# A third weight slot, a second early branch tile, moved silu steps, in-order copies on another engine, and a V stage with squares one tile behind

### What does this kernel compute?

```python
def even_layer(x, cond, h0f, h0b, p):
    shift, scale, gate = adaln(cond, p["ada_w"], p["ada_b"])
    h = x * (1 + scale) + shift
    proj = h @ p["w_in"]
    ya, hf, hb = ssd_mixer(proj[..., :A_IN], h0f, h0b, p)
    yb = conformer_conv_mixer(proj[..., A_IN:], p)
    y = jnp.concatenate([ya, yb], axis=-1) @ p["w_out"]
    x = layer_norm(ALPHA * x + gate * y, p["ln_g"], p["ln_b"])
    return x, hf, hb

def conformer_conv_mixer(pb, p):
    val, glu_gate, gate = jnp.split(pb, 3, axis=-1)
    u = val * jax.nn.sigmoid(glu_gate)
    u = depthwise_conv(u, p["b_conv_w"], p["b_conv_b"], B_CONV // 2, B_CONV // 2)
    u = jax.nn.silu(layer_norm(u, p["b_ln_g"], p["b_ln_b"]))
    return u * jax.nn.silu(gate)

def chunk_gmlp_mixer(pc, p):
    u, v, gate = jnp.split(pc, 3, axis=-1)
    v = layer_norm(v, p["c_ln_g"], p["c_ln_b"])
    vc = v.reshape(b, L // C_CHUNK, C_CHUNK, C_GROUPS, C_GROUP_DIM)
    s = jnp.einsum("gij,bcjgd->bcigd", p["c_ws"].astype(v.dtype), vc)
    s = s + p["c_bs"].T.astype(v.dtype)[:, :, None]
    return u * s.reshape(b, L, C_WIDTH) * jax.nn.silu(gate)
```

### Which lines change?

- A third slot `wg` is added for the glu weights. Block 2 goes into it at the start, and blocks then take `wg`, `w0`, `w1` in turn. POOL waits for ("tr", 2, 7) ahead of the first tap tables.
- The zeroing of `rawpad` moves on DVE from block 3 to block 6, ahead of that block's sums, and waits until block 5's weights are used.
- `NORMS` has other steps. `in_order` moves from ACT's program to DVE's, with four copies in place of three ACT instructions.
- `ybT1` is loaded in the scan next to `ybT0`, residual tiles 4 and 5 before `ybT2`; the second `ln_tiny` call of the first four tiles stands a step later.
- V stage: ACT squares tile c after it has copied tile c + 1. `ada(1, 4)`, `ada(1, 5)` and DVE's gates go between V tile 9 and `tr1(5)`, with their weights in `We0` and `We1`. K's products stand after block 1, and DVE's `spatial_sums` between the sums of block 2; `Kt` is written over `bsB`. Loads of `wsTb`, `bsB` and `adabg1` are issued earlier.
- Tail: DVE waits for the LayerNorm rows after the first residual and no longer before it, and SP issues their load after ("gated", 15, 0) instead of ("gated", 15, 2).

```diff
@@ lifetimes
-    We = [kt(A.buf("We%d" % i, 8 * 512, BF16, 9, 10)) for i in range(2)]
-    Kt = A.buf("Kt", 2048, F32, 8, 9).rearrange("p (g i) -> p g i", g=16)
-    bsB = A.buf("bsB", 2048, F32, 8, 8)
+    We = [kt(A.buf("We%d" % i, 8 * 512, BF16, 8, 10)) for i in range(2)]
+    bsB = A.buf("bsB", 2048, F32, 7, 9)
+    Kt = bsB.rearrange("p (g i) -> p g i", g=16)
+    wg = A.buf("wg", 8 * 384, BF16, 0, 1)
@@ loads
-        loads["glu", ct] = (block(wflat[ct % 2], 384), wglu_d[ct])
+        loads["glu", ct] = (block((wflat + [wg])[ct % 3], 384), wglu_d[ct])
-            loads["ada", L, blk] = (block(wflat[blk - 4], 512), ada_d[L][blk])
+            loads["ada", L, blk] = (We[blk - 4] if L else block(wflat[blk - 4], 512), ada_d[L][blk])
-    NORMS = (1, 3, 6, 10, 13, 15, 18, 22)
+    NORMS = (2, 4, 7, 10, 14, 16, 19, 22)
@@ pool_program
         e.dma_start(out=wtab, in_=btoep_d).then_inc(*M.up("wtab_in", "wtab", 16))
+        load(("glu", 2), "wg")
...
+        e.wait_ge(*M.at(("tr", 2, 7)))
         toeplitz(0, 0)
-        load(("glu", 2), "w0", ("w used", ("glu", 0)))
-        load(("glu", 3), "w1", ("w used", ("glu", 1)))
+        load(("glu", 3), "w0", ("w used", ("glu", 0)))
+        load(("glu", 4), "w1", ("w used", ("glu", 1)))
@@ sp_program
         load_branch(0)
+        load_branch(1)
         for i in range(4):
             load_resid(i)
         e.wait_ge(*M.at(("yaT", 23)))
-        load_branch(1)
+        for i in (4, 5):
+            load_resid(i)
         load_branch(2)
...
-        e.wait_ge(*M.at(("gated", 15, 2)))
+        e.wait_ge(*M.at(("gated", 15, 0)))
         for j, n in enumerate(("lng1", "lnb1")):
@@ pe_program
                 v_tile(0, 2 * kp + m)
+        ada(1, 4)
+        ada(1, 5)
         tr1(5)
...
             M.note("v_mm", ("w used", ("v", vb)))
-        e.wait_ge(*M.at("wsT"))
-        for gq in range(4):
...
-        ada(1, 4)
-        ada(1, 5)
+            if vb == 1:
+                e.wait_ge(*M.at("wsT"))
+                for gq in range(4):
@@ act_program
-            if 25 <= n < 33:
-                in_order(n - 25)
@@ dve_program
-            if ct == 3:
+            if ct == 6:
                 e.wait_ge(*M.at("xs"))
+                e.wait_ge(*M.at(("w used", ("glu", 5))))
                 for q in range(2):
                     e.memset(rawpad[q], 0.0).then_inc(*M.up("xbc_dve", "pads"))
...
+        def in_order(ct):
+            e.wait_ge(*M.at(("ybP", ct)))
+            if ct:
+                e.wait_ge(*M.at(("yn", ct - 1)))
+            for tb in range(3):
+                o, a = ybN[:, tb * 512:(tb + 1) * 512], places(ybP, tb, 0)
+                if tb == 0:
+                    for s in range(2):
+                        e.tensor_copy(o[:, s * 256:(s + 1) * 256].rearrange("p (m q) -> p m q", q=8), a[:, s].rearrange("p q m -> p m q"))
+                else:
+                    i = e.tensor_copy(o.rearrange("p (m q) -> p m q", q=8), a.rearrange("p q m -> p m q"))
+            i.then_inc(*M.up("ybN_dve", ("ybN", ct)))
...
+            if 25 <= n < 33:
+                in_order(n - 25)
             if n - 1 in NORMS:
                 branch_gate(NORMS.index(n - 1))
...
         for i in range(10):
             v_tile(0, i)
+        for blk in (4, 5):
+            gates(1, blk)
         tr1(5)
         for vb in range(4):
             for i in range(10 if vb == 0 else 0, NT):
                 v_tile(vb, i)
+                if vb == 2 and i < 4:
+                    spatial_sums(i)
...
         e.wait_ge(*M.at(("gated", 15, 2)))
-        e.wait_ge(*M.at(("lnB", 1)))
         for c in range(NT + 1):
             if c < NT:
                 residual(1, c, c)
             if c:
+                if c == 1:
+                    e.wait_ge(*M.at(("lnB", 1)))
```

More of the change, by code:

```diff
@@ new lines, in emit @@
+    lnd3 = A.buf("lnd3", 4 * 96, F32, 0, 1.5).rearrange("p (c s h) -> p c s h", c=4, s=3)
+    acS = A.buf("acS", NTOK, BF16, 0, 2)
+    nlf = A.buf("nlf", 512, F32, 0, 1.5)
+    rem = [A.buf("rem%d" % v, 512, F32, 0, 1.5) for v in range(2)]
+    midb = [A.buf("midb%d" % v, 512, BF16, 0, 1.5) for v in range(2)]
+    tsA = [A.buf("tsA%d" % q, 512, F32, 0, 1.5) for q in range(2)]
+    ub = [A.buf("ub%d" % q, 8 * XW, BF16, 0, 1.5).rearrange("p (q m) -> p q m", q=8) for q in range(2)]
+    sgp = [A.buf("sgp%d" % q, 8 * NPOS, BF16, 0, 1.5).rearrange("p (q m) -> p q m", q=8) for q in range(2)]
@@ L296, in emit @@
+    Xb = [A.buf("Xb%d" % q, 8 * XW, BF16, 1, 1.5).rearrange("p (b m) -> p b m", b=8) for q in range(3)]
+    wtab = A.buf("wtab", 64 * 40, BF16, 0, 1.5)
+    m16h = A.buf("m16h", 128, BF16, 0, 1.5)
+    wts = [A.buf("wts%d" % q, 640, BF16, 1, 1.5).rearrange("p (s a c) -> p s a c", s=5, a=8) for q in range(NWT)]
     by_block = lambda ap: ap.rearrange("p (b m) -> p b m", b=8)
@@ L485, in pool_program @@
         for ct in range(2, 8):
[L486 to L487 removed]
+            if ct < 5:
+                load(("glu", ct + 3), ("wg", "w0", "w1")[ct - 2], ("w used", ("glu", ct)))
+            elif ct > 5:
+                load(("xbc", 0) if ct == 6 else ("z", 0), "w%d" % (ct - 6), ("w used", ("glu", ct)))
             toeplitz(ct, 0)
@@ L699, in sp_program @@
         e.wait_ge(*M.at(("yaT", 23)))
-        load_branch(1)
+        for i in (4, 5):
+            load_resid(i)
         load_branch(2)
-        for i in range(4, NT):
+        for i in range(6, NT):
             load_resid(i)
@@ L1460, in act_program @@
         for i in range(10):
-            v_tile(0, i, before)
-            before = (0, i)
+            v_tile(0, i)
+            if i:
+                v_squares(0, i - 1, before)
+                before = (0, i - 1)
+        v_squares(0, 9, before)
+        before = (0, 9)
         tr1(5)
+        last = None
         for vb in range(4):
             for i in range(10 if vb == 0 else 0, NT):
-                v_tile(vb, i, before)
-                before = (vb, i)
+                v_tile(vb, i)
+                if last:
+                    v_squares(*last, before)
+                    before = last
+                last = (vb, i)
+        v_squares(*last, before)
         e.wait_ge(*M.at("v var"))
@@ L1939, in dve_program, with spatial_sums @@
         e.memset(vs2, 0.0).then_inc(*M.up("v_dve", "vs2 zero"))
+        def spatial_sums(gq):
+            if gq == 0:
+                e.wait_ge(*M.at("bsB"))
+            e.wait_ge(*M.at(("K", gq)))
+            for j in range(4):
+                gg = gq * 4 + j
+                stt(Kt[:, gg, :], ps[M.at_bank(("K", gq))][:, j * 128:(j + 1) * 128], P("clnb", gg, gg + 1), bsB[:, gg * 128:(gg + 1) * 128],
+                    ALU.mult, ALU.add, ("Kt", gq), "v_dve")
         def v_tile(vb, c):
@@ L1965, in dve_program @@
             ts(vc, vc, vvar[:, c:c + 1], vnmr[:, c:c + 1], ALU.mult, ALU.add, ("Vn", c), "v_dve")
-        e.wait_ge(*M.at("bsB"))
-        for gq in range(4):
-            e.wait_ge(*M.at(("K", gq)))
-            for j in range(4):
-                gg = gq * 4 + j
-                stt(Kt[:, gg, :], ps[M.at_bank(("K", gq))][:, j * 128:(j + 1) * 128], P("clnb", gg, gg + 1), bsB[:, gg * 128:(gg + 1) * 128],
-                    ALU.mult, ALU.add, ("Kt", gq), "v_dve")
-        for blk in (4, 5):
-            gates(1, blk)
-        e.wait_ge(*M.at(("gate", 1, 5, 1)))
         for g in range(16):
```

108 lines of the change are left out of this document (44 added, 64 removed).

### What did one profiled run look like?

How to read it: one execution, slowest core, us unless ns; L and a number is a source line. 1 busy time by engine, 2 the same in 40 slices (tenths; PEclk the granted TensorE clock), 3 DMA queues, 4 the chain that set the end, 5 groups by cost and what they waited for, 6 DMA issues and landing times.

```text
span 1324.1 us, 19498 instructions; the slowest of 8 cores (1312.9 to 1324.1 us)
## 1 busy us (share of the span) xinstructions
PE 1024.3 (77%) x5788; PEld 532.3 (40%) x5788; DVE 751.9 (57%) x1131; ACT 597.9 (45%) x1139; POOL 276.0 (21%) x299
## 2 busy tenths in 40 slices
PE   0596987898766767677566695887797799999994
PEld 0353544554333434334334342443343344444441
DVE  6445877593664755663245663376333655555576
ACT  2232322455666575677666534255555111111454
POOL 1014634534114101310122100284300000000000
PEclk9997999899888887798867887898898899999997
DMA  9969966755233223142637760600322373221121
GB/s 163 232 165 113 121 126 89 102 118 126 69 71 76 61 65 81 29 83 71 115 78 126 142 147 11 212 1 1 96 39 57 64 141 66 49 48 17 64 80 80
DMA packets 58260, 119.02 MB, mean 90 GB/s; under 512 B 28464, under 2 KB 38448, under 8 KB 54064
## 3 DMA queue, kind: packets, MB, share of 16 engines
q0 software_dynamic: 8496, 47.39, 23.0%
q1 hardware_dynamic: 49664, 70.39, 22.1%
HBM read 133.29 MB, written 31.85 MB: 125 GB/s over the span
## 4 chain that ended last, share of the span: by engine, by line
PE 41%; DVE 20%; ACT 15%; issue 13%; DMA 8%; DVEq 1%; another core or an unknown queue 1%; ACTq 0%; SPq 0%; POOL 0%; POOLq 0%
PE ps L1117 13%; PE ps L804 7%; PE ps L1088 4%; DMA xres<-xin 3%; ACT junk L1138 3%; PE ps L973 3%; PE ps L848 3%; PE ps L859 3%; ACT L1138 2%; PE ps L877 2%; DVE resid L1493 2%; DMA yn<-ybN 2%; ACT Y L1199 2%; DVE vs L1943 1%; DVE yv L1485 1%
## 5 line engine op out<-in xcount | busy, mean ns | idle before, releaser
L1117 PE MATMUL ps<-yaT,wslot 128*128 128x512 bf16 x768 | 169.0, 380 | 0.0
L804 PE MATMUL ps<-hT,wslot 128*128 128x512 bf16 x576 | 137.2, 400 | 31.3 <-DMA wslot<-wglu 11.5
L1138 ACT ACTIVATE tuA<-ps 128x512 f32<-128x512 f32 x96 | 57.3, 597 | 185.6 <-PE ps L1117 143.1
L859 PE MATMUL ps<-rawpad,diagA 128*128 128x256 bf16 (+1 forms) x256 | 62.8, 401 | 67.1 <-ACT xaT L1138 36.4
L1117 PEld LDWEIGHTS ps<-yaT,wslot 128*128 128x128 bf16 x768 | 74.7, 98 | 87.8 <-issue 1.4
L848 PE MATMUL ps<-hT,wslot 128*128 128x512 bf16 x384 | 97.0, 410 | 14.4 <-DVE state L1485 7.3
L1138 ACT ACT_TABLE_LOAD x54 | 69.3, 1283 | 76.6 <-PE ps L1117 18.1
L804 PEld LDWEIGHTS ps<-hT,wslot 128*128 128x128 bf16 x576 | 58.0, 102 | 108.4 <-issue 49.9
L1088 PE MATMUL ps<-wslot,yaT 128*128 128x512 bf16 x384 | 89.2, 394 | 14.8 <-ACT yaT L1138 7.7
L407 POOL TENSOR_TENSOR wts<-m16h,wtab 128x640 bf16<-128x640 bf16 x64 | 83.5, 1335 | 66.5 <-DMA xs<-xres 57.5
L1485 DVE TENSOR_TENSOR Lf<-Lf,Lb 128x512 f32<-128x512 f32 x48 | 34.2, 713 | 96.2 <-ACT Lb L1138 96.2
(11 more groups left out here) (239 smaller groups left out, 2020.3 us busy)
## 6 DMA issues: line engine op xcount, KB each, us to landing
wslot<-ada POOLq DMA_DIRECT2D x8, 1024.0 KB, 11.9
wslot<-wug POOLq DMA_DIRECT2D x16, 512.0 KB, 5.1
Y<-Yc SPq DMA_DIRECT2D x8, 784.0 KB, 9.0
Y<-Y SPq DMA_DIRECT2D x8, 784.0 KB, 7.4
xres<-xin SPq DMA_DIRECT2D x12, 512.0 KB, 44.9
wslot<-wglu POOLq DMA_DIRECT2D x8, 768.0 KB, 17.2
yout<-resid SPq DMA_DIRECT2D x12, 512.0 KB, 2.6
xs<-xres SPq DMA_DIRECT2D x8, 512.0 KB, 10.0
```

The lines of the kernel that those rows point to most:

```text
L804: i = e.matmul(p, w[:, k, j * 128:(j + 1) * 128], hT[:, k, tb * 512:(tb + 1) * 512], start=(k == 0), stop=(k == 7))
L859: i = e.matmul(p[:, 0:n], diagA[jt % 2][:, k, :], rawpad[jt % 2][:, base + k:base + k + n], start=(k == 0), stop=(k == 3))
L1117: i = e.matmul(p, w[:, k, j * 128:(j + 1) * 128], yaT[k // 2][:, k % 2, tb * 512:(tb + 1) * 512], start=(k == 0), stop=(k == 7))
L1138: return e.activation(out, in_, fn, **kw).then_inc(*M.up(sem, done))
```

### What were the times without the change?

| | |
|---|---|
| runs of the kernel | 1317.58 us median of 3 (1315.93 to 1318.33) |
| the profiled execution's own time | 1325.6 us |
| its span (slowest core, core 1) | 1324.1 us; the other cores 1312.9 to 1323.6 |
| mean granted clock of PE, by core | 0.896 to 0.899 of full speed |
| dies, median of their cores | 1318.4 and 1317.5 us |
| instructions | 19498 |

### Did it help?

The edit saved 4.2% of the run time.

The changed kernel takes 1263.51 us (median of 4 runs, fastest 1261.52) where the kernel before takes 1317.95 beside it: a ratio of 0.9581, with a 95% interval of 0.9551 to 0.9611, or 55 us less. The forecast was 1248 in a range of 1228 to 1274. The direction and the range hold; of the 69.4 us of the sum, 55 came. One of the 4 runs, with one die at a clock of 0.78, took 1371 us; such runs count in the medians here and in no ratio.

The account below looks back on a forecast made before the run. PE, busy 77% of the span, was the engine to compare with, trading work with ACT in the scan. Terms 11 - 1 + 0 + 10 + 10 + 8 + 29 + 2.4 = 69.4 us off 1317.6 gave 1248, range 1228 to 1274.

Parts of the forecast that it names:

- Third slot: Third glu block: PE's 10.96 us wait for weights goes, gain 11 us, less 1 us for the extra early load.
- rawpad memsets: Two DVE memsets of 1.35 us moved before block 6's sums: delay covered by the bank rotation, 0 us.
- NORMS: Scan: silu moved to steps where ACT loads that table anyway, saving eight loads and x_tok waits; gain 10 us.
- rival 1: Scan does not follow ACT: a ring through DVE leaves ACT's savings slack, both tens go, 1268 us; chance 0.20.
- in_order: Scan: copies moved from ACT to DVE take 25.4 us off ACT; gain 10 us, bounds 0 and 16.
- Branch tile: Output projection after the scan: second branch tile loaded early removes PE's wait up to ACT's last yaT copy; gain 8 us.
- V stage: V stage: PE sets the tiles' pace, and waits for yaT and Kt go; gain 29 us, bounds 22 and 33.
- Tail: Tail: first residual no longer waits 5.73 us for LayerNorm rows; gain 2.4 us, from 1 to 3.
- The base: Whole kernel: sum made against a 1325.6 us execution but taken from the 1317.58 us median, assuming no term grows with the difference.
- Rival 3: Port shared by DVE and POOL: in_order copies and memsets are held up, 10 to 15 us, 1258 to 1263; chance 0.03.
- Rival 4: Scan: in_order's waits for stores hold up DVE's whole step, 1339 us, deciding above 7.4 us a step; chance 0.03.

Follow-up runs that it names:

- e5: Changed kernel with the load into wg issued later, behind POOL's wait for the stored latent tokens: 1261.09 us, ratio 0.9543.
- e10: Changed kernel with the edits of e5, e6, e7 and e9 together: 1249.41 us, ratio 0.9436.
- e1: Changed kernel with the silu steps (NORMS) of before, all else kept: 1266.86 us, ratio 0.9609.
- e6: Changed kernel with DVE's branch_norm behind the two chunk_states of its step in place of ahead of them: 1258.18 us, ratio 0.9514.
- e2: Changed kernel with in_order back in ACT's program, three ACT copies in place of DVE's four: 1277.83 us, ratio 0.9691.
- e11: Changed kernel with branch tile 1 loaded behind the scan's last yaT, as before: 1272.60 us, ratio 0.9621.
- e7: Changed kernel with ACT's copy of the last yaT ahead of LayerNorm's scaling of residual tiles 2 and 3: 1262.18 us, ratio 0.9543.
- e3: Changed kernel with ACT's square right behind its own tile's copy in the V stage, as before: 1280.81 us, ratio 0.9724.
- e4: Changed kernel with ada, K, DVE's spatial sums and gates at their old places, squares still a tile behind: 1270.70 us, ratio 0.9643.
- e12: Changed kernel with the tail's old waits for the LayerNorm rows and their load behind the last gated third: 1267.16 us, ratio 0.9580.
- e8: Changed kernel with the sign of aneg_b applied by ACT instead of DVE: 1265.55 us, ratio 0.9577.
- e9: Changed kernel with two gated parts of glu block 2 ahead of aneg_b, and the next group's weights loaded before POOL's first state products: 1265.32 us, ratio 0.9573.

### Why was the prediction right or wrong?

Right in direction, range and in most mechanisms; the sum was 14 us too large.

- *Third slot, 11 - 1.* The 10.96 us went, and from dt to step 0 the gain is 215.35 - 205.28 = 10.1. **The 1 us for the extra load was mis-sized**: 3.7 us in the table after, 4 to 7 by e5, e10 and their siblings. Even the upper bound of 3.4, bytes over the rate of the busiest slice, was low (0.79 MB at the 163 GB/s of the first slice is 4.8 us, an estimate): the input tiles queued behind it were what DVE waited for. I had looked at the order of the tables and not at SP's tiles.
- *rawpad memsets, 0.* Right: 1.35 us each at 234.31 and 235.93, conv2 to step 0 unchanged.
- ***NORMS, 10: the step that failed.*** The eight loads went (58 to 50 over the whole trace), 1 us net came by e1's table, 3.7 by its ratio, and 4.4 by before less after over both quarters. I had counted part of the loads and the x_tok wait as gained. The loads' share came as 21 us less waiting for xaT and was taken back by waits for Lf, fins, state and x_tok (e1): rival 1 was right for this term. Of the 21.3 us that the prediction names as the upper price of the eight switches, at most 3.7 came. That wait for x_tok is still 4.0 us, although the normalising pass now starts behind the copy (390.99 against 389.99), so the pass was not its cause. Of the waits that grew, those for the state belong to DVE's 3.8 us, which I had not placed where they were moved *to*: behind the state updates they cost less, and steps 12 to 24 are 6.5 us shorter (e6).
- *in_order, 10.* 14.5 by e2, within the bounds of 0 to 16, so rival 1 was wrong for this one: DVE pays 2.0 us and not 2.4, and the loop reached its floor. Its next bound is named above, the store.
- *Branch tile, 8.* 6.4 by e11's table, 5.3 by its ratio. The wait that I took was that of the slowest core. The next limit, ACT's yaT, was named rightly, but not that ACT's own order holds it up behind LayerNorm (e7).
- *V stage, 29.* 316.24 less 288.77 from V to out1: 27.5. e3 (17.1 in the table) and e4 (5.7) leave 4.7 that neither edit alone brings back. The wait for yaT, 7.7 us before and under 3 in both, can be most of it; both edits undone together were not run.
- *Tail, 2.4.* 1.3 by the table, 0.5 by e12: DVE's wait for the rows is gone, but PE's first 16 products took 5.30 us in place of 3.61, at a granted clock of 0.68 in place of 1.00, and DVE waited for these.
- *The base.* I took the sum from the median although it was made on an execution 8 us above it. Part of that excess was in the very waits that the change removes (17.5 against 15.0 us at the branch tile). By the table the terms fall 9 us short (61 for 69), most of it NORMS and the early load. The other 5 to 6 us lie between the table and the runs, and I put them down to this base. The spans on record bear that out in part: the median core took 1317.9 us in the profiled execution, and 1310.0 to 1316.9 in the 17 other runs of before whose cores are on record and that enter the ratios.
- *Not forecast:* 2.1 us between step 36 and out0, also there with the tile late (e11); its cause was not looked for in a run.

Rival 3, the shared port, was right in its mechanism for the copies and wrong in its price. The copies that met POOL took up to 0.81 us (256 columns) and 1.38 us (512) in place of 0.39 and 0.62, but over the eight cores only 15 of 256 did, where the prediction had 6 of 32; on core 1 they cost 1.3 us together. The second memset stood beside a tap table for about 0.8 us on each core and took 1.35 us as the first did. Both agree with the Trainium skill's "SBUF — State Buffer", section "Who interferes with whom", which names copies among the instructions that can take the pair shared with GpSimd and leaves out those with at most one SBUF input outside the two-port modes; a memset has none. Whether these copies run in such a mode no row shows. Rival 4's mechanism is visible, 14.1 us of DVE waiting for stores, but at 1.8 us a block (14.1 over eight) it is far from the 7.4 at which it decides.

### What carries over to other kernels?

When a cost is moved off one engine's step, price it where it lands as well: what stands behind it in that engine's program, and who waits for that. When a load is added to a full queue, charge at least its bytes over the rate to the next transfer that is waited for, unless a row shows slack. When waits for one engine are removed from a ring of steps, ask which wait ends last next: here 21 us went and most came back under other names. And size a wait, and whether two engines meet, on all cores: here the slowest core had the longest wait for the branch tile, and none of the copies that met POOL.

### What did the runs show of the hardware?

A product of DVE with two operands in SBUF took 10.83 us beside POOL's tables (e8), where the same product takes 0.56 behind them in the changed kernel. A 32-column tensor_scalar took 11.84 beside them and 0.17 behind them (e9). Both lasted until POOL's run of 12 tables had ended. DVE's `ub`, with one operand in PSUM and one in SBUF, passed beside them in 1.14 us for two parts (e9, core 0). The Trainium skill's "SBUF — State Buffer", section "Who interferes with whom", says that a DVE instruction with two SBUF inputs contends with a GpSimd instruction that reads SBUF; the rows of the product agree. So turning the tensor_scalar over to ACT did not free DVE there, and in e9 a later place was no better.

DVE's copies beside POOL's short products were held up as well. In the changed kernel and the eleven experiments with these copies on DVE, 2869 of them met no instruction of POOL, and the longest took 0.65 us; 203 did, with medians of 0.73 us (256 columns) and 1.05 us (512), up to 1.5 us.
